# The pooling projection moves from eighth to fifth among nine, and its running sums move ahead of a weight split and the short convolution on GpSimd

### What is the reference?

```python
z = x @ w_in                                   # 256 x 1024 by 1024 x 2304
(p_in, sb, scg, sh, qf, kf, vf, ca, cg) = jnp.split(z, ...)   # nine groups of 256 columns
y_pool = pool_mixer(p_in, pool_w, pool_scale)  # running sums over 2, 4, 8, 16 tokens, then a small product
y_sconv = sb * causal_depthwise_conv(scg * sh, sconv_w)       # 3 taps
y_attn = diff_attention(rope(q), rope(k), v, ...)             # softmax(q1 k1) - lam * softmax(q2 k2), times v
y_conf = conformer_conv(ca, cg, conf_dw, ...)  # 31 taps
x = layer_norm(DN_ALPHA * x + concat(y_pool, y_sconv, y_attn, y_conf) @ w_o)
x = layer_norm(DN_ALPHA * x + ffn(x))
```

### What does the change do?

The pooling group becomes the fifth of the nine projections; SCG, SH and SB each come one place later, V stays last. On GpSimd `window_sums` now stands ahead of the split of unit 7 and of `short_window`. Which units GpSimd splits, the places of the scores between the projections, and all of VectorE's and ScalarE's program order stay as they are.

```diff
 POOL_G, SB_G, SCG_G, SH_G, Q_G, K_G, V_G, CA_G, CG_G = range(9)
-Z_ORDER = [CA_G, CG_G, Q_G, K_G, SCG_G, SH_G, SB_G, POOL_G, V_G]
+Z_ORDER = [CA_G, CG_G, Q_G, K_G, POOL_G, SCG_G, SH_G, SB_G, V_G]
...
                     nc.gpsimd.tensor_tensor(rope_qc[:, n], z[g], cos, ALU.mult).then_inc(rope_scaled, 1)
+                window_sums(l)
                 lo_of_unit(Z_UNIT[l] + 7)
                 short_window(l)
-                window_sums(l)
                 pool.wait_ge(o_ms, l + 1)
```

### Where does the old version spend its time?

How to read it: one execution, slowest core, us unless ns; L and a number is a source line. 1 busy time by engine, 2 the same in 40 slices (tenths; PEclk the granted TensorE clock), 3 DMA queues, 4 the chain that set the end, 5 groups by cost and what they waited for, 6 DMA issues and landing times.

```text
span 1492.9 us, 21166 instructions
## 1 busy us (share of the span) xinstructions
PE 1435.6 (96%) x7337; PEld 1203.0 (81%) x7337; DVE 1214.9 (81%) x1296; ACT 957.5 (64%) x1066; POOL 116.3 (8%) x90
## 2 busy tenths in 40 slices
PE   6898999999997999999999999999999999999996
PEld 6776999989775788788888878878888887887884
DVE  6977444467887998898799899889879989988997
ACT  5234433434344777877778777787777877768774
POOL 1542000002451000000000000000000000000000
PEclk9889999999797999999999999999999999999998
DMA  9623655545325999899899989979979999998992
GB/s 310 228 93 106 201 177 194 187 152 174 108 92 192 322 379 367 308 377 376 306 366 379 334 307 379 380 265 378 377 276 368 373 354 317 388 373 294 379 382 87
DMA packets 201187, 425.64 MB, mean 285 GB/s; under 512 B 7846, under 2 KB 49466, under 8 KB 201146
## 3 DMA queue, kind: packets, MB, share of 16 engines
q1 hardware_dynamic: 199594, 420.64, 78.8%
q10 hardware_dynamic: 1296, 4.33, 0.9%
q0 software_dynamic: 256, 0.13, 0.0%
HBM read 424.02 MB, written 1.05 MB: 285 GB/s over the span
## 4 chain that ended last, share of the span: by engine, by line
PE 90%; DVE 6%; POOL 2%; ACT 1%; issue 1%; DMA 1%; POOLq 0%; DVEq 0%; SPq 0%
PE bank L1182 27%; PE bank L1184 27%; PE bank L1183 27%; PE bank L1418 2%; PE bank L1465 2%; PE bank L1455 2%; DVE work L841 1%; PE bank L1234 1%; POOL work L505 1%; DVE w_lo L777 1%; DVE stats L812 1%; DMA raw<-in_w_in_dram 1%; DVE xs L824 0%; DVE xs L818 0%; POOL work L508 0%
## 5 line engine op out<-in xcount | busy, mean ns | idle before, releaser
L788 DVE TENSOR_TENSOR w_lo<-raw,w_hi 128x1024 fp32r<-128x1024 f32 x676 | 783.5, 1223 | 45.6 <-ACT w_hi L586 45.1
L586 ACT ACTIVATE w_hi<-raw 128x1024 fp32r<-128x1024 f32 x678 | 682.3, 1060 | 82.4 <-PE bank L1184 80.2
L1182 PE MATMUL bank<-w_hi,a_hi 128*128 128x512 f32 (+1 forms) x992 | 392.5, 396 | 0.2 <-DVE a_lo L804 0.2
L1184 PE MATMUL bank<-w_hi,a_lo 128*128 128x512 f32 (+1 forms) x992 | 383.7, 387 | 0.0
L1183 PE MATMUL bank<-w_lo,a_hi 128*128 128x512 f32 (+1 forms) x992 | 383.2, 386 | 0.0
L1182 PEld LDWEIGHTS bank<-w_hi,a_hi 128*128 128x128 f32 x992 | 186.8, 188 | 38.1 <-issue 1.9
L1183 PEld LDWEIGHTS bank<-w_lo,a_hi 128*128 128x128 f32 x992 | 186.9, 188 | 37.9 <-issue 1.9
L1184 PEld LDWEIGHTS bank<-w_hi,a_lo 128*128 128x128 f32 x992 | 186.5, 188 | 38.4
L1182 PE MATMUL bank<-w_hi,h_hi 128*128 128x512 f32 x536 | 210.3, 392 | 0.0
L1184 PE MATMUL bank<-w_hi,h_lo 128*128 128x512 f32 x536 | 208.8, 390 | 0.0
L1183 PE MATMUL bank<-w_lo,h_hi 128*128 128x512 f32 x536 | 208.7, 389 | 0.0
(11 more groups left out here) (188 smaller groups left out, 1033.9 us busy)
## 6 DMA issues: line engine op xcount, KB each, us to landing
raw<-in_moe_wg_dram SPq DMA_DIRECT2D x114, 1024.0 KB, 6.9
raw<-in_moe_wu_dram SPq DMA_DIRECT2D x113, 1024.0 KB, 7.2
raw<-in_moe_wd_dram SPq DMA_DIRECT2D x109, 1024.0 KB, 6.8
raw<-in_w_in_dram SPq DMA_DIRECT2D x18, 1024.0 KB, 6.1
raw<-in_ffn_wg_dram SPq DMA_DIRECT2D x11, 1024.0 KB, 5.2
raw<-in_ffn_wu_dram SPq DMA_DIRECT2D x11, 1024.0 KB, 5.4
raw<-in_ffn_wd_dram SPq DMA_DIRECT2D x11, 1024.0 KB, 4.9
raw<-in_w_o_dram SPq DMA_DIRECT2D x8, 1024.0 KB, 8.5
```

The costliest lines, as they stand in the source:

```text
L586: nc.scalar.activation(w_hi[:, n % SPLIT_SLOTS, part], raw[:, n % RAW_SLOTS, part], ACT.Copy).then_inc(w_hi_ready, 1)
L788: nc.vector.tensor_tensor(w_lo[:, slot, part], raw[:, n % RAW_SLOTS, part], w_hi[:, slot, part].bitcast(F32), ALU.subtract).then_inc(w_lo_ ...
L1182: nc.tensor.matmul(target, s_hi, m_hi, start=first, stop=False)
L1184: return nc.tensor.matmul(target, s_lo, m_hi, start=False, stop=last)
```

### How long did it take before?

| | |
|---|---|
| device time, three runs | 1496.04, 1496.2, 1497.59 us, median 1496.2 |
| profiled execution, first to last instruction | 1492.9 us, mean granted TensorE clock 0.974 |
| busy: TensorE / VectorE / ScalarE / GpSimd | 1435.6 / 1214.9 / 957.5 / 116.3 us |
| layer 0, TensorE's idle ahead of the first scores (L1233) | 5.88 us, ends at 58.71 |
| layer 0, TensorE's wait for the running sums (L1347) | 1.46 us, ends at 105.49 |
| GpSimd's split of unit 7 (L524) | layer 0: 48.74 to 54.98; layer 1: 372.06 to 376.77 |
| GpSimd's running sums (L505 to L511) | layer 0: 91.48 to 105.44; layer 1: 409.33 to 423.30 |
| fifth eviction on ScalarE begins (L608) | layer 0: 46.26; layer 1: 369.58 |

### What was expected?

The prediction took TensorE to carry the end of the mixers' stretch, with only brief stops. Its terms, -2.9 + 3.8 + 1, gave about +2 us and 1498 us, range 1491.5 to 1502.

### What happened to the run time?

The edit hardly moved the run time (+0.18%).

| | before | changed |
|---|---|---|
| device time, median (runs) | 1494.91 us (12) | 1497.51 us (12) |
| lowest to highest | 1492.76 to 1497.59 | 1494.77 to 1500.62 |
| profiled execution, first to last instruction | 1492.9 us | 1492.8 us (its device time 1494.77 us) |
| busy TensorE / VectorE / GpSimd | 1435.6 / 1214.9 / 116.3 us | 1436.7 / 1212.9 / 114.1 us |

The ratio is 1.0018 with a 95% interval of 1.0009 to 1.0026: the changed kernel is slower by 2.7 us (the medians lie 2.6 us apart), with 1.3 to 3.9 us inside the interval. Its profiled execution is the fastest of its twelve, so the two spans alone would hide the loss.

A forecast was written before the change was run, and what follows sets the result against it.

The forecast's parts named there:

- The forecast of 1498 us, about +2 us: Whole kernel: -2.9 us from removed waits, +3.8 us in layer 1 and +1 us in layer 0, about +2 us.
- The likeliest class, within 0.2%: Whole kernel: device time changes by no more than 0.2% either way, given a chance of 0.43.
- The waits for the running sums go: -2.9 us: End of the mixers' stretch, both layers: TensorE no longer waits for the running sums, 1.5 us in layer 1; -2.9 us.
- GpSimd holds VectorE, and total holding counts: Ahead of layer 1's first score rows: GpSimd stalls VectorE's SBUF operations, about 7 us before, 6 plus 4.7 us after.
- The sums take 14 us in their new place: GpSimd, layer 1: the running sums start at about 370 us behind the fifth eviction, with unit 7's split at about 383.
- Layer 1 loses about 3.8 us: Layer 1, second scores: 3 to 4 us more holding delays the probabilities, swallowing rope's gain; about 3.8 us lost.
- Rope gains about 1 us in each layer: Ahead of the first scores: rope on K escapes the split but lies beside the sums, gaining about 1 us per layer.
- Layer 0 loses about 1 us: Layer 0's mixers: 2 us of slack absorbs part of the added VectorE holding, leaving about 1 us lost.
- The other side, 1491 us if nothing were given back: Mixers: taps finish before the split, so both waits and part of layer 0's 5.88 us idle go; about 1491 us.

### Why was the prediction right, and which sizes in it were off?

The main cause: GpSimd's sums and its split of unit 7 now both fall on VectorE's taps of the conformer convolution ahead of the first score rows, so the first probabilities come late, and TensorE stands still ahead of the second scores for 5.0 us in layer 1 (0.6 us before) and 1.3 us in layer 0 (none before). That costs a little more than the removed waits for the sums give back. With all fifteen taps put behind the first score rows, and nothing else changed, the kernel took 1485.5 us instead of 1497.5, which was measured apart from it, and 10.4 us less than the kernel before measured beside it.

**The forecast of 1498 us, about +2 us.** Measured 1497.51 us, ratio 1.0018 (1.0009 to 1.0026). The likeliest class, within 0.2%, came in, near its edge. That the time was met to 0.5 us is partly luck: the kernel before has a median of 1494.91 us in twelve runs, not the 1496.2 us of three runs that the forecast started from, and the change in time was +2.7 us where the sum had +1.9.

**The waits for the running sums go: -2.9 us.** Right. TensorE had waited 1.46 and 1.5 us; in the changed kernel no such wait is left. From the second score rows to the normalisation both layers together are 3.28 us shorter in one execution and 2.59 us in another.

**GpSimd holds VectorE, and total holding counts.** Right, and it is the step that decided. The prediction put the holding ahead of layer 1's first score rows at about 7 us before and 6 + 4.7 us after. The eighteen taps there took 3.42 + 14.12 = 17.54 us in the changed kernel; at 0.404 us for an undisturbed one (ten took 4.04 us) they need 7.3 us, so they were held for 10.3 us. Before, rope's add was held for 3.7 us and fifteen taps for 3.4 us. The prediction gave 6 us for the sums without a working, but the parts agree as well: the three taps ahead of rope and the first five behind it were held for about 6.0 us beside the sums, and one tap, which began at 378.56, took 4.78 us beside the split. With the split put ahead of the sums again (1496.3 us), the first score rows of layer 1 came 20.01 us after the fifth eviction instead of 20.16, and part of the idle time moved to another place: ahead of the first scores. Without the sums' additions, fifteen taps took 6.02 us.

The Trainium skill states such a hold in SBUF — State Buffer, section "SBUF: two separate sides": the port pair that VectorE and GpSimd share is "an exclusive lock, not a bandwidth split". The trace agrees: a VectorE add took 4.38 us beside a GpSimd split of 4.71 us and 0.69 us away from it.

**The sums take 14 us in their new place.** Off. They took 11.0 us (367.34 to 378.35 us): fourteen was what they took at the old place, where two of the additions, beside VectorE's own long splits, took 3.0 and 3.2 us instead of 1.6 and 1.3. The holding came out right because it was estimated apart from that length.

**Layer 1 loses about 3.8 us.** Right in direction, low in size. The first score rows are 3.08 us late, as forecast; but the second scores then ran 1.8 us longer, which no term had, so the stretch from the fifth eviction to the second score rows grew by 4.86 us. After the 5.0 us standstill all their products ran at the lower of TensorE's two clock levels (granted 0.50, 1.2 GHz); before, the first three of eight pairs ran at the full 2.4 GHz, 0.69 us a pair instead of 1.22. The third and the fourth pair of the kernel before, and then the first of the changed one:

```profile
393.34 0.69 PE L1234 MATMUL bank<-work 32*128 32x256 f32 x2
394.30 1.22 PE L1234 MATMUL bank<-work 32*128 32x256 f32 x2
...
391.83 1.22 PE L1234 MATMUL bank<-work 32*128 32x256 f32 x2
```

**Rope gains about 1 us in each layer.** Too low for layer 0: its idle time ahead of the first scores fell from 5.88 us to 3.2 us and, in a second execution, 2.0 us; in layer 1 the 1.2 us wait went altogether. It did not matter, as the prediction had it: what TensorE gained ahead of the first scores it waited ahead of the second.

**Layer 0 loses about 1 us.** The step behind it was off: the prediction let 3 to 4 us more holding run against 2 us of slack. The first score rows came only 1.3 us later after the fifth eviction (22.28 instead of 20.97 us), in a second execution 0.7 us, since before the change the split had already held layer 0's three taps ahead of rope (6.81 us for three). In one execution the stretch lost nothing (36.94 against 37.02 us), in the other 1.1 us (38.15 us). They differ in the clock of the second scores: three pairs at the full level in the first, none in the second. So where the 1 us did come in, it came with the lower clock, at which the time from the first to the second score rows was 1.9 us longer, and the prediction had no such term.

**The other side, 1491 us if nothing were given back.** Its condition, taps that finish ahead of the split, did not hold. With eight of the fifteen taps put behind the first score rows the changed kernel took 1490.6 us; the same move in the kernel before changed nothing (ratio 1.0004, 0.9996 to 1.0013). So the gain of the change was real and hidden behind the taps.

What stays open: why the changed kernel spreads wider (1494.8 to 1500.6 us in twelve runs) than the one before (1492.8 to 1497.6). From the first to the second score rows layer 0 took 14.66 us in one execution and 16.53 us, at the lower clock, in another, which would be 1.9 us of it; two traces are too few to settle it.

### What carries over to other kernels?

Moving a helper engine's work to where its data is ready frees the wait at the end, but it lands on whatever another engine does then. Add up how long the helper holds that engine ahead of its next urgent result, and move the work that can wait (here the taps) behind that result in the same change. A wait that vanishes at one point is only a gain if the next wait downstream does not grow by as much.

### What did the runs show of the hardware beyond that?

TensorE's clock fell while TensorE was busy: in the kernel before, layer 1's second scores, products with 32 rows of input, kept TensorE busy for 9.94 of 10.00 us at a mean granted clock of 0.63. Three pairs took 0.69 us each and the next five 1.22 us, with no idle time between them. In layer 0 the same scores began without any idle time ahead of them (0.6 us in layer 1), and the clock fell there too, in the fourth pair (1.02 us). How many pairs ran at the full level differs between runs: none in layer 1 of the changed kernel, behind its standstill of 5.0 us, and seven in layer 0 with all fifteen taps moved, with no idle time ahead. What sets it stays open. The Trainium skill, in TensorE: Matmul & The Clock Gate, section "What's actually happening", has two levels, 1.2 and 2.4 GHz, and nothing between; the pairs' times in layer 1, 0.69 or 1.22 us, agree.

The holding of VectorE by a split lasts about as long as the split, and holding goes both ways. A rope product that reads one operand from PSUM took 0.68 us while a split ran, as it does elsewhere. Operations with two operands in SBUF were held, and one with a single SBUF operand and a column of scalars too: two such products, which open the convolution, took 5.88 us beside layer 0's split of unit 5 (36.57 to 41.21) and the product behind it, and 0.61 us in layer 1 with nothing beside them. All rows are of the kernel before:

```profile
36.79 5.88 DVE L838 TENSOR_SCALAR work<-work,cols 128x256 f32<-128x256 f32 x2
...
356.16 0.61 DVE L838 TENSOR_SCALAR work<-work,cols 128x256 f32<-128x256 f32 x2
...
372.23 0.68 DVE L850 TENSOR_TENSOR work<-bank,rope_cs 128x512 f32<-128x512 f32 x1
...
413.67 3.00 POOL L505 TENSOR_TENSOR work<-work 128x530 f32<-128x530 f32 x1
```

GpSimd's additions of 530 and 514 columns took 3.0 and 3.2 us at the old place beside VectorE's weight splits (one from 412.91 to 415.74), but 1.59 and 1.34 us in layer 1's new place. Not every GpSimd instruction holds VectorE that long: in the kernel before, from 378.66 on, five taps took 2.42 us (2.0 undisturbed) while GpSimd ran two products of the short convolution (378.55 to 380.86).
